# Stick-breaking attention run beside the paged decode, in slots, with sigmoids and a running product

## The diff under test

Prompt attention and decode run together in 138 slots. A slot has the K transposes, the logits and the value products of one pair of pages, and in the first 86 slots also 2 or 3 steps of prompt attention and 2 to 4 tap operations. The gathers start as soon as `hT` has been spilled. Prompt tiles are now 128 queries by up to 512 keys, with tokens in reverse order, so that a scan along the row goes from the nearest key to the farthest; `A = sigmoid(z) * product of sigmoid(-z)`, with ScalarE making both sigmoids and VectorE a multiplying scan with a carry between tiles. A is then transposed on TensorE, evicted by ScalarE, and multiplied by V, 128 keys at a time. The causal mask is added to the diagonal tile by a matmul. Decode uses the same form; its value product now has V as the stationary operand and 4 columns moving, which needs no transposes of the output. There are 8 K buffers and 12 V buffers. The convolution's input is loaded one channel block at a time, and its sums go out to HBM and are reloaded for the LayerNorm, which follows decode.

```diff
+        NQT = 4 * NSAMP * NPG // 8
+        NU = NQT // 4
+        NSLOT = NQT + 10
+        NKS, NVS = 8, 12
+        ASLOT = 86
+        steps_of = lambda k: range(NSTEP * min(k, ASLOT) // ASLOT, NSTEP * min(k + 1, ASLOT) // ASLOT)
...
+        def pe_att_step(s):
+            t = s
+            if t < NTL:
+                h, ib, c0, w = tiles[t]
+                if t >= 2:
+                    pe.wait_ge(s_sg, 2 * (t - 1))
...
+                    pe.matmul(ZB_[t % 2][:, 0:w], lhsT=q_, rhs=kT[:, h, c0:c0 + w], start=True, stop=True).then_inc(s_z, 1)
+            t = s - 3
+            if 0 <= t < NTL:
+                pe.wait_ge(s_a, t + 1)
+                if t >= 1:
+                    pe.wait_ge(s_Te, t)
+                for i in range(w // 128):
+                    k = pe.transpose(out=TA[:].bitcast(BF16)[:, i * 128:(i + 1) * 128], in_=Af[t % 2][:, i * 128:(i + 1) * 128], identity=identb)
+            t = s - 5
+            if 0 <= t < NTL:
+                pe.wait_ge(s_Te, t + 1)
+                for i in range(w // 128):
+                    k = pe.matmul(OA[:, 0:128], lhsT=Vtok[:, c0 // 128 + i, h * 128:(h + 1) * 128], rhs=ATf[t % 2][:, i, :],
+                                  start=(t_first(t) and i == 0), stop=(t_last(t) and i == w // 128 - 1))
...
+        def act_att_step(s):
...
+                act.copy(out=ATf[t % 2][:].rearrange("p i x -> p (i x)")[:, 0:w], in_=TA[:].bitcast(BF16)[:, 0:w]).then_inc(s_Te, 1)
...
+                    act.activation(out=Bf[t % 2][:, 0:w], in_=z_, func=AF.Sigmoid, scale=SCALE, bias=bsb[:, h:h + 1]).then_inc(s_sg, 1)
+                    act.activation(out=Kf[t % 2][:, 1:w + 1], in_=z_, func=AF.Sigmoid, scale=-SCALE, bias=sm[:, 18 + h:19 + h]).then_inc(s_sg, 1)
...
+        def dve_att_step(s):
...
+                dve.tensor_tensor_scan(out=Xf[t % 2][:, 0:w + 1], data0=Kf[t % 2][:, 0:w + 1], data1=ones_w(w + 1), initial=c_,
+                                       op0=ALU.mult, op1=ALU.mult).then_inc(s_sc, 1)
...
+                dve.tensor_tensor(out=Af[t % 2][:, 0:w], in0=Bf[t % 2][:, 0:w], in1=Xf[t % 2][:, 0:w], op=ALU.mult).then_inc(s_a, 1)
...
+        def pool_dec():
+            pool.wait_ge(s_set, 11)
+            pool.wait_ge(s_hmm, 76)
+            pool.wait_ge(d_hsp, 16)
+            for j in range(NQT + VLAG):
+                if j < NQT:
+                    pool_k_pair(j)
+                if j >= VLAG:
+                    pool_v_pair(j - VLAG)
...
+        def pe_slots():
+            for k in range(NSLOT):
+                for s in steps_of(k):
+                    pe_att_step(s)
+                if k < NQT:
+                    pe_dec_T(k)
+                if 1 <= k <= NQT:
+                    pe_dec_S(k - 1)
+                if k % 4 == 3 and 7 <= k < 4 * NU + 7:
+                    pe_dec_AT((k - 7) // 4)
+                if 9 <= k < NQT + 9:
+                    pe_dec_AV(k - 9)
+
+        def act_slots():
+            for k in range(NSLOT):
+                if k % 4 == 1 and 5 <= k < 4 * NU + 5:
+                    act_dec_sg((k - 5) // 4)
+                if k % 4 == 0 and 8 <= k < 4 * NU + 8:
+                    act_dec_AT((k - 8) // 4)
+                if 1 <= k <= NQT:
+                    act_dec_ev(k - 1)
+                for s in steps_of(k):
+                    act_att_step(s)
+
+        def dve_slots():
+            ci = 0
+            for k in range(NSLOT):
+                if k % 4 == 2 and 6 <= k < 4 * NU + 6:
+                    dve_dec_A((k - 6) // 4)
+                if k >= 10 and (k - 10) % (4 * UPG) == 4 * UPG - 1:
+                    dve_dec_O((k - 10) // (4 * UPG))
+                if 1 <= k <= NQT:
+                    dve_dec_ev(k - 1)
+                for s in steps_of(k):
+                    dve_att_step(s)
+                left = max(ASLOT - k, 1)
+                for _ in range((NCV - ci + left - 1) // left):
+                    dve_conv_op(ci)
+                    ci += 1
...
         def pe_program():
...
-            pe_attn()
+            pe_dec_new()
+            pe_slots()
             pe_ln()
-            pe_dec_new()
-            pe_dec()
             pe_norm(N_MEM)
```

More of the change, by code:

```diff
@@ L619, in build_nc @@
[L619 to L625, removed]
-        tiles = []
[L629 to L632, removed]
+        NQT = 4 * NSAMP * NPG // 8
@@ L633, in build_nc @@
+        TA, OA = ps[2], ps[3]
+        ones_w = lambda w: onesf[:, 0:1].to_broadcast([128, w])
+        tiles = []
+        for h in range(NH):
+            for ib in range(8):
+                c0, row = ib * 128, []
+                while c0 < TP:
+                    w = min(512, TP - c0)
+                    row.append((h, ib, c0, w))
+                    c0 += w
+                row += [(h, ib, TP, 512), (h, ib, TP + 512, 512)]
+                tiles += row
         NTL = len(tiles)
-        t_first = lambda t: tiles[t][2] == 8 + 4 * tiles[t][1] + 3
@@ L635, in build_nc @@
-        t_last = lambda t: tiles[t][2] == 0
-        t_mask = lambda t: tiles[t][2] - 8 - 4 * tiles[t][1] if tiles[t][2] >= 8 + 4 * tiles[t][1] else -1
-        n_masked = [sum(t_mask(u) >= 0 for u in range(t + 1)) for t in range(NTL)]
+        NSTEP = NTL + 6
+        t_first = lambda t: tiles[t][2] == 128 * tiles[t][1]
+        t_last = lambda t: tiles[t][2] == TP + 512
         n_last = [sum(t_last(u) for u in range(t + 1)) for t in range(NTL)]
+        n_blk = [sum(tiles[u][3] // 128 for u in range(t + 1)) for t in range(NTL)]
@@ new lines, in act_att_step @@
+        def act_att_step(s):
+            t = s - 6
+            if 0 <= t < NTL and t_last(t):
+                h, ib, c0, w = tiles[t]
+                act.wait_ge(s_O, t + 1)
+                act.copy(out=oT_sb[:, h, ib * 128:(ib + 1) * 128], in_=OA[:, 0:128]).then_inc(s_oc, 1)
+            t = s - 4
+            if 0 <= t < NTL:
+                w = tiles[t][3]
+                act.wait_ge(s_T, t + 1)
+                if t >= 2:
+                    act.wait_ge(s_O, t - 1)
+                act.copy(out=ATf[t % 2][:].rearrange("p i x -> p (i x)")[:, 0:w], in_=TA[:].bitcast(BF16)[:, 0:w]).then_inc(s_Te, 1)
+            t = s - 1
+            if 0 <= t < NTL:
+                h, ib, c0, w = tiles[t]
+                act.wait_ge(s_z, t + 1)
+                if t >= 2:
+                    act.wait_ge(s_a, t - 1)
+                z_ = ZB_[t % 2][:, 0:w]
+                if c0 < TP:
+                    act.activation(out=Bf[t % 2][:, 0:w], in_=z_, func=AF.Sigmoid, scale=SCALE, bias=bsb[:, h:h + 1]).then_inc(s_sg, 1)
+                    act.activation(out=Kf[t % 2][:, 1:w + 1], in_=z_, func=AF.Sigmoid, scale=-SCALE, bias=sm[:, 18 + h:19 + h]).then_inc(s_sg, 1)
+                else:
+                    act.activation(out=Bf[t % 2][:, 0:w], in_=z_, func=AF.Sigmoid, scale=sm[:, 0:1], bias=sm[:, 2 + h:3 + h]).then_inc(s_sg, 1)
+                    act.activation(out=Kf[t % 2][:, 1:w + 1], in_=z_, func=AF.Sigmoid, scale=sm[:, 1:2], bias=sm[:, 10 + h:11 + h]).then_inc(s_sg, 1)
@@ L642, in sp_attn, with sp_taps @@
+        def sp_taps():
             sp.wait_ge(s_hD, 76)
             sp.wait_ge(d_usp, 32)
[L644 to L674, removed]
@@ new lines, in sp_taps @@
+            for m in range(4):
+                if m >= 2:
+                    sp.wait_ge(s_cvo, 62 * (m - 1))
+                sp.dma_start(out=uxm[m % 2][:], in_=u_scr_p[:, m * (30 + TP):(m + 1) * (30 + TP)]).then_inc(d_um[m % 2], 16)
+                sp.dma_start(out=usm[m % 2][:].rearrange("p b r -> p (b r)"), in_=u_scr_s[:, m * NSAMP * 34:(m + 1) * NSAMP * 34]).then_inc(d_um[m % 2], 16)
+                if m >= 1:
+                    sp.wait_ge(s_cvo, 62 * m)
+                    sp.dma_start(out=acc_scr[:, (m - 1) * NT:m * NT], in_=acm[(m - 1) % 2][:]).then_inc(d_ac, 16)
@@ new lines, in build_nc, with pool_k_pair @@
+        pg_of = lambda p: (4 * (p // (8 * UPG)) + p % 8 // 2) * NPG + NPG - 1 - (p // 8 % UPG * 2 + p % 2)
+        def pool_k_pair(j):
+            for p in (2 * j, 2 * j + 1):
+                c = pg_of(p)
+                if p >= NKS:
+                    pool.wait_ge(s_dT, p - NKS + 1)
+                pool.indirect_dma_start(out=Kst[p % NKS][:, :], out_offset=None, in_=poolk[:, :],
+                                        in_offset=bass.IndirectOffsetOnAxis(ap=idx[:, c:c + 1], axis=0)).then_inc(d_K[j % (NKS // 2)], 16)
@@ new lines, in pool_v_pair @@
+        def pool_v_pair(j):
+            if j >= NVS // 2:
+                pool.wait_ge(s_av, j - NVS // 2 + 1)
+            for p in (2 * j, 2 * j + 1):
+                c = pg_of(p)
+                pool.indirect_dma_start(out=Vst[p % NVS][:, :], out_offset=None, in_=poolv[:, :],
+                                        in_offset=bass.IndirectOffsetOnAxis(ap=idx[:, c:c + 1], axis=0)).then_inc(d_V[j % (NVS // 2)], 16)
+        VLAG = 6
+        def pool_dec():
[7 more added lines that the diff above has]
+                    pool_v_pair(j - VLAG)
@@ new lines, in pe_dec_new @@
```

(96 more changed lines are left out.)

545 lines of the change are left out of this document (189 added, 356 removed).

## The computation

```python
def stick_breaking_block(q, k, v, q_pos, k_pos, b_sb):
    z = jnp.einsum('bqhd,bkhd->bhqk', q, k).astype(jnp.float32) * (HEAD_DIM ** -0.5)
    z = z + b_sb.astype(jnp.float32)[None, :, None, None]
    causal = k_pos[None, :] < q_pos[:, None]
    log_keep = jnp.where(causal, jax.nn.log_sigmoid(-z), 0.0)
    after = lax.cumsum(log_keep, axis=3, reverse=True) - log_keep
    a = jnp.where(causal, jnp.exp(jax.nn.log_sigmoid(z) + after), 0.0)
    return jnp.einsum('bhqk,bkhd->bqhd', a.astype(v.dtype), v)

# in a layer: h = rms_norm(x); one projection gives u (gated), q, k, v, q_mem and the gates
c = depthwise_causal_conv(u_ext, p['w_dw'], p['b_dw'])            # 31 taps, 512 channels
c = jax.nn.silu(layer_norm(c, p['g_conv_ln'], p['b_conv_ln']))
o = stick_breaking_sweep(q, k_all, v_all, past_len, p['b_sb'])    # k_all: past pages (decode) and new keys
y_mem = memory_attend(qm, mem_k, mem_v)
merged = gates[:, :, 0] * y_conv + gates[:, :, 1] * y_sb + gates[:, :, 2] * y_mem
x = x + merged @ p['w_o']
x = x + jnp.square(jax.nn.relu(rms_norm(x, p['g_mlp']) @ p['w_up'])) @ p['w_down']
```

## Baseline

| | |
|---|---|
| runs | 4315.69, 4343.11 and 4445.24 us (median 4343.11) |
| profiled execution | 4313.88 us; span of the trace on the slowest core 4312.8 us |
| spans of the cores | 4185.6 to 4312.8 us |
| PE busy | 3130.6 us (73%) |
| DVE busy | 1169.3 us (27%) |
| ACT busy | 1069.6 us (25%) |
| POOL busy | 577.0 us (13%) |
| DMA | 349.01 MB, 81 GB/s mean |

### One profiled run, no edit

One profiled execution on the slowest core, in us unless ns is written; L12 is line 12 of the kernel. 1 busy time (PEld: TensorE's weight loads), 2 busy tenths in 40 slices (PEclk: granted clock), 3 DMA queues, 4 the chain that ended last, 5 costly groups with the idle time before them and its releaser, 6 DMA issues.

```text
span 4312.8 us, 49768 instructions; the slowest of 8 cores (4185.6 to 4312.8 us)
## 1 busy us (share of the span) xinstructions
PE 3130.6 (73%) x17760; PEld 1556.7 (36%) x17760; DVE 1169.3 (27%) x1818; ACT 1069.6 (25%) x1846; POOL 577.0 (13%) x607
## 2 busy tenths in 40 slices
PE   2689996887883434434445477777895999999998
PEld 1444442332332323323322233333343444444444
DVE  2222115555551111111113211211213332222333
ACT  3343135676762212212212111111102000000000
POOL 0000000000003545455550000000000000000000
PEclk9889998999996767667766588888896999999999
DMA  8523301000006999898886633323281544555654
GB/s 198 122 76 61 81 1 41 1 1 1 1 1 100 146 141 141 141 150 137 146 151 117 118 49 54 54 45 52 48 160 39 75 56 62 73 69 69 79 69 113
DMA packets 237446, 349.01 MB, mean 81 GB/s; under 512 B 11979, under 2 KB 159307, under 8 KB 232329
## 3 DMA queue, kind: packets, MB, share of 16 engines
q0 software_dynamic: 212400, 274.77, 42.9%
q1 hardware_dynamic: 24809, 71.07, 5.0%
HBM read 593.46 MB, written 27.91 MB: 144 GB/s over the span
## 4 chain that ended last, share of the span: by engine, by line
PE 65%; another core or an unknown queue 10%; ACT 7%; issue 7%; DMA 6%; DVE 5%; ACTq 0%; DVEq 0%; SPq 0%; POOLq 0%
PE pb L186 26%; PE pb L193 17%; PE pb L665 4%; PE pb L666 4%; DMA w<-w_in 4%; PE pb L1285 3%; PE pb L901 2%; PE pb L911 2%; ACT KT L920 2%; PE pb L994 1%; DVE xn L270 1%; PE pb L673 1%; ACT junk L254 1%; DVE cacc L718 1%
## 5 line engine op out<-in xcount | busy, mean ns | idle before, releaser
L186 PE MATMUL pb<-hT,w 128*128 128x512 bf16 (+1 forms) x3648 | 610.4, 323 | 15.3 <-DVE qT L448 8.5
L901 PE MATMUL pb<-cstb,Kst 128*128 128x128 bf16 x2048 | 183.6, 255 | 470.5 <-issue 203.5
L193 PE MATMUL pb<-w,ffq 128*128 128x512 bf16 x2304 | 498.6, 379 | 13.4 <-DVE ffq L1454 13.4
L186 PE MATMUL pb<-h2T,w 128*128 128x512 bf16 (+1 forms) x3072 | 475.3, 318 | 0.8 <-DVE h2T L1391 0.8
L186 PEld LDWEIGHTS pb<-hT,w 128*128 128x128 bf16 x3648 | 284.4, 99 | 338.2 <-issue 73.0
L837 POOL DMA_INDIRECT Kst<-poolk,idx x256 | 240.9, 941 | 1016.8 <-ACT cT L777 801.6
L901 PEld LDWEIGHTS pb<-cstb,Kst 128*128 128x128 bf16 x2048 | 152.4, 116 | 507.3 <-issue 507.1
L193 PEld LDWEIGHTS pb<-w,ffq 128*128 128x128 bf16 x2304 | 224.8, 98 | 284.2 <-issue 14.1
L186 PEld LDWEIGHTS pb<-h2T,w 128*128 128x128 bf16 x3072 | 231.7, 98 | 245.8 <-issue 3.7
L927 DVE COPY KT<-pb 128x1024 bf16<-128x1024 bf16 x128 | 88.5, 691 | 773.3 <-remote 488.4
L1442 ACT ACTIVATE sqf<-pb 128x512 f32<-128x512 f32 (+1 forms) x192 | 83.9, 471 | 839.1 <-PE pb L186 838.9
(11 more groups left out here) (213 smaller groups left out, 3065.8 us busy)
## 6 DMA issues: line engine op xcount, KB each, us to landing
w<-w_in POOLq DMA_DIRECT2D x21, 2048.0 KB, 14.4
w<-w_up POOLq DMA_DIRECT2D x16, 2048.0 KB, 24.9
w<-w_dn POOLq DMA_DIRECT2D x32, 1024.0 KB, 9.5
xt<-x_prev SPq DMA_DIRECT2D x9, 1024.0 KB, 6.9
xt<-x_own SPq DMA_DIRECT2D x8, 1024.0 KB, 10.1
w<-w_o POOLq DMA_DIRECT2D x4, 2048.0 KB, 22.5
xr<-x_own SPq DMA_DIRECT2D x32, 256.0 KB, 6.3
y_own<-x SPq DMA_DIRECT2D x8, 1024.0 KB, 6.6
```

What stands on the lines that cost most here:

```text
L186: i = pe.matmul(bank[:, 0:n], lhsT=wt[:, k, mcol * 128:(mcol + 1) * 128], rhs=src[:, k, tok0:tok0 + n], start=(k == 0), stop=(k == kc - 1))
L193: i = pe.matmul(bank[:, :], lhsT=src[:, k, tok0:tok0 + 128], rhs=wt[:, k, :], start=(k == 0), stop=(k == kc - 1))
L901: t = pe.transpose(out=TB[p % 2][:].bitcast(BF16)[:, h * 128:(h + 1) * 128], in_=Kst[p % NKS][:, h * 128:(h + 1) * 128], identity=identb)
```

## Measured

The kernel now needs 11.8% less time.

| | before | after |
|---|---|---|
| median of 10 runs | 4343.13 us | 3835.51 us |
| range | 4290.91 to 4742.29 us | 3790.25 to 4065.46 us |
| profiled span, slowest core | 4312.8 us | 3791.1 us |
| PE busy | 3130.6 us | 2892.6 us |
| DVE busy | 1169.3 us | 1357.2 us |

The ratio of after to before is 0.882, with a 95% interval of 0.877 to 0.888, some 510 us.

What follows compares the result with a forecast made beforehand. VectorE was to bound the first 86 slots (808 us), gathers the other 42 (315 us); with 25 and 65 us around them the stretch takes 1213 us, 394 us less, so the kernel takes 3950 us, range 3830 to 4130 us.

Steps and rivals of the forecast that it cites:

- The two stages overlap: Stretch from 655 to 2262 us: attention and decode run at once, so it takes 1213 us in place of 1607 us.
- VectorE sets the first 86 slots: Slots holding attention and decode: 687 us of VectorE work, 8.0 us a slot; at 85% busy 9.4 us a slot, 808 us.
- the scans: VectorE in the first 86 slots: 224 added scans, on average 457 wide, about 1.33 us each, 297 us.
- The other 42 slots run at the gathers' bandwidth: Slots without attention: the gathers set the pace at 7.5 us a slot, 315 us.
- The row behind the 7.5 us: Decode's profile row before the change: 469 gathers in 882 us, 7.5 us for the four of one slot.
- ScalarE has about 6.3 us a slot: First 86 slots: two sigmoids and an eviction per tile, 2.6 tiles, 0.6 us or less each, plus 1.0 us decode eviction.
- Start, drain, reload and LayerNorm take 90 us: Around the slots: 25 us of start and drain, 65 us for reloading the conv sums and the LayerNorm.
- All that follows moves up unchanged: Everything behind the stretch keeps its length and starts earlier, the stretch being 394 us shorter.
- the forecast's stretch: The part of the kernel from 655 to 2262 us, 1607 us before the change, forecast at 1213 us after.
- The strongest way to a slower kernel: First 86 slots: engines take turns, 19.3 us a slot, 1660 us, kernel about 4800 us; slower by over 2% given 0.04.

## Afterwards

### Why the prediction was right, and which of its steps did not hold on every core

The forecast was 3950 us, with 3830 to 4130 us as its range; the kernel took 3835.5 us (before 4343.1), at the range's lower end. That it lies inside is partly luck: this is the median of all ten executions, and the median of those that the ratio compares is 3805 us. The main cause of the gain is shown: attention and decode used to stand one behind the other, and now they run at once. With attention put back ahead of decode, in its new form, the kernel took 4175.9 and 4230.3 us, so the overlap is worth about 400 of the 510 us. On cores 0 to 3 the new forms are worth some 30 us. The rest is on cores 4 to 7, where decode has stalls of 10 us and more that cores 0 to 3 do not have: the slowest core, one of these, took 127 us longer than core 0 before the change, and 13 us longer after it. Why they became less no run shows.

Point by point:

- **The two stages overlap, since one left the DMA engines at 2% and the other left the compute engines waiting.** Right. 1582 us of attention and decode, up to the last value product, became 1068 us on the slowest core.
- **VectorE sets the first 86 slots, with 687 us of work, 85% busy, 808 us.** Right in the main on cores 0 to 3, with the size too high: 630 us of work, 85% busy, 736 to 743 us. With 115 us of the convolution's taps taken off VectorE these slots lost 71 to 79 us there; with half of TensorE's decode work taken off 32 to 41 us; without gathers nothing. So VectorE has the largest part, and TensorE's work, on which each step of attention also waits, a smaller one. On the slowest core (633 us of work in 762 us) the same cut of the taps gave 27 us and the cut of TensorE's work 54 us, so there VectorE is not shown to be the limit. The work was smaller mostly for the scans: forecast at 1.33 us on average, 297 us, from a 256 wide one of 0.743 us; they took 258 us, and one of 513 elements 1.28 us.
- **The other 42 slots run at the gathers' bandwidth, 7.5 us each, 315 us.** Right on cores 0 to 3 as to the cause, with the size too high: 282 to 284 us, 6.7 us each, at 164 GB/s. With gathers of 16 rows in place of 128 they took 200 to 206 us, and with none 155 us. On cores 4 to 7 it did not hold: core 5 took 288 us, and with the small gathers, at 26 GB/s, still 289 us. Only with no gathers did it fall, to 156 us. The DMA engines are as full there (1.02) with the large gathers, but taking the bytes away uncovers nothing: the stalls that come with any gather hold the stretch at the same length. The row behind the 7.5 us was read from the slowest core, stalls included (cores 0 to 3 did the same decode at 6.4 us a slot); besides, its 469 gathers were counted over 860 us and divided into 882, and 860 gives 7.3 us.
- **ScalarE has about 6.3 us a slot.** Its terms, three operations of 0.6 us for each of 2.6 tiles and 1.0 us of eviction, make 5.7 us, and 5.7 us were measured, though a 512 wide sigmoid took 0.79 us. The forecast does not rest on it.
- **Start, drain, reload and LayerNorm take 90 us.** They took 14 us and 72 us.
- **All that follows moves up unchanged.** Right, but for where the stretch was cut. The stages from the merge on are the same to 1 us. Memory attention seems to go from 234 to 183 us, since the forecast's stretch ended at 2262 us: the 234 us hold 22 us up to decode's last value product, and 27 us more up to the first projection, which in the kernel after are counted with the LayerNorm.

The sum missed by 128 us on the profiled spans of the slowest core: 46 us in the 86 slots, 27 us in the other 42, 4 us in the parts around them, and 51 us behind them, of which 49 are that cut.

The strongest way to a slower kernel was that the engines take turns in a slot, at 19.3 us. A slot took 8.9 us on the slowest core, and that is close to VectorE's 7.4 us of work in it; the engines overlap well, with steps of attention three and five apart on TensorE.

Packing attention into 86 slots was not the cause of the gain. Spread over all 128 gathering slots the kernel took 3675.4 and 3690.1 us, about 120 us less. On core 0 a gathering slot then takes 6.4 us, the pace at which the kernel before gathered alone there, so the attention costs next to nothing beside the transfers; packed, its 86 slots leave the DMA engines at 0.79, and the 42 behind them wait for bytes.

One rule of the Trainium skill bears on the gathers' issue, "SBUF — State Buffer", section "Who interferes with whom". It has VectorE operations with two inputs in SBUF contend with GpSimd's instructions that read it, and two-port modes block it. The trace of the slowest core has a K gather's issue at 0.94 us in the slots without attention and at 1.34 us between 700 and 1300 us, where VectorE works at two-input operations most of the time; on core 0 the 1.41 us there fell to 1.22 us with the convolution's taps cut to 64 columns, but also to 1.21 us with gathers of 16 rows, which take 0.85 us without attention. So the trace agrees that an issue takes longer beside VectorE; which port is the cause no run here shows, and spans on GpSimd are rough. It set nothing in the 86 slots: on core 0 they lasted 738 us without any gather, and 741 us with all.

### What to carry to other kernels

Two stages that leave each other's resource idle are worth running at once, and the gain can come near the shorter one: here 514 of 628 us on the slowest core, and about 415 us on core 0. Spread the short stage over the whole of the long one before tuning either: it gave another 120 us here.

A high busy share names a candidate for the limit, and the cheap test is to take a fifth of that work away. Read it on more than the slowest core, and compare each core with itself: with a fifth of VectorE's work gone, cores 0 to 3 lost 71 to 79 us, core 5 lost 27 and core 7 none, and a look at the slowest core of each run alone would have cleared VectorE. And to test a transfer's limit, cut its bytes and its count apart: here cutting the bytes gave some 80 us on four cores and next to nothing on the other four, and leaving the gathers out gave some 130 us on all.

### What the runs showed of the hardware

In the slots without attention the same work took 282 to 284 us on cores 0 to 3 with 4 gathers of 128 rows a slot (DMA share 1.05, 164 GB/s), 200 to 206 us with 4 gathers of 16 rows, and 155 to 157 us with none. On core 5 it took 288, 289 and 156 us, and the granted clock was 0.67, 0.71 and 0.91.

A gather of 16 rows costs GpSimd nearly as much as one of 128: 0.85 and 0.94 us, with about 0.27 us to the next. At 1.1 us each 174 small gathers filled 194 of 200 us on core 0, so their issue is the likely limit there; no run varies it alone.

With gathers in flight cores 4 to 7 have stalls of 10 us and more in decode, up to 20.7 us in the kernel before, and cores 0 to 3 have none, nor has any core without gathers. In a stall TensorE's instructions come 0.73 us apart, where otherwise 16 transposes take 1.05 us. They come with 26 GB/s as with 161. Their cause is open.

The section "Instruction fetch mechanics" of "Runtime: NRT & Kernel Launch" in the Trainium skill says that instructions are brought in blocks of 16 KiB, 256 each, and that crossing a block is mostly hidden. The 16 packets with 0.26 MB agree with the size of a block. Without gathers, at one block per 10 us, the longest such pause of TensorE's transposes is 1.9 us. Whether a block comes late when gathers are in flight no run here shows.

With half of TensorE's decode work gone its granted clock in the 86 slots fell from 0.76 to 0.62 on core 0, and a matmul of decode's logits took 396 ns in place of 337 (700 to 1300 us). With attention alone, TensorE busy 309 of 599 us, the clock was 0.50 throughout, its lower level, where the old attention, busy 514 of 628 us, had 0.93. Work taken off TensorE in a stage that waits often is partly given back.
